# Moving the half-sums from GpSimd to VectorE and reordering VectorE's work in a seven-product feed-forward

## The chip, the cores and the metric

The kernel runs on one core of a Trainium2 chip. The metric is the device time of one execution in microseconds. Engines are named TensorE (PE), VectorE (DVE), ScalarE (ACT), GpSimd (POOL) and SyncE (SP).

## The reference

One layer of an encoder trunk on x of 1 x 512 x 1024 in float32, D_FF = 2816:

```
x = x + 0.5 * swiglu(rms_norm(x, ffn1_norm), ffn1_gate, ffn1_up, ffn1_down)
x = x + hybrid_mixer(rms_norm(x, mix_norm), ...)     # linear attention | differential attention | short conv
x = x + 0.5 * swiglu(rms_norm(x, ffn2_norm), ffn2_gate, ffn2_up, ffn2_down)
return rms_norm(x, final_norm)

swiglu(h, wg, wu, wd) = (silu(h @ wg) * (h @ wu)) @ wd
```

The change touches only the two up projections, `h @ wg` and `h @ wu` of either swiglu.

## The kernel before, in words

x lies transposed in SBUF as 8 tiles `x[:, k, :]` of 128 features x 512 tokens. Each float32 operand is split in two parts, hi (a copy rounded to fp32r, made by ScalarE) and lo (the rest, made by VectorE), and each product is three matmuls: hi by hi, hi by lo, lo by hi (`three`, L497 to L501). The norm's gain is multiplied into the operand; the 1/rms (`rinv`) is applied to the results.

The up projections have 22 pairs of column tiles (gate and up). In `ffn_up` (one call for each feed-forward part, f = 0 and 1) the first PLAIN = 4 pairs are done plainly (`pair(m)`), from weight slabs `raw`, loaded by SyncE and split into `w_hi` and `w_lo` in two slots: slab s + 2m is the gate, s + 2m + 1 the up tile of pair m. `split_hi(s)` (L995) is ScalarE's half, `split_lo(s)` (L1369) VectorE's. In the first part slabs 0 and 1 are handled in pieces at the start, so pair 1 uses slabs 2 and 3, pair 2 slabs 4 and 5.

The other FAST = 18 pairs are "units" v = 2i + b, b = 0, 1 being the buffer. A unit computes the 2 x 2 block product (gate and up columns by two token halves) with seven block products instead of eight. It needs sums of blocks on both sides:
- of the activations, once for each part: S1 to S4 in `s_raw`, made by GpSimd in `activation_sums` (L436 to L447) out of `xg`, the scaled x, which ScalarE writes in `scaled_x` (L1003). They are split into `s_hi` (L1062) and `s_lo` (L1422).
- of the weights, for each unit: T1 = raw + raw_u (GpSimd, L429), T3 (GpSimd, L433), T2 = `t2` (VectorE, L1429), T4 = `t4` (VectorE, L1437), split in three groups `ga`, `gb`, `gc`: hi at L1073, L1080, L1112, lo at L1442, L1447, L1452. The gate tile of a unit is loaded into `raw`, the up tile into `raw_u[:, b]` (L349), which waits for `gc_lo` of two units before.

TensorE's order in a loop step is m1, m2 of unit v, then m4, m3 of unit v - 1, then m6, m5, m7 of unit v (L662 to L667); m7 is the "seventh product", L643. ScalarE takes copies of the bank in which several products add up, `take(q)`, L1088: `snap[0]` after m1, `snap[1]` after m6, `snap[2]` after m7; m7 waits for `snap[1]`. VectorE forms the four quarters of the result from the copies and PSUM: `c11_added` (L1497), `c11_scaled` (L1502), `c21` (L1465), `c12` (L1471), `c22` (L1459), and multiplies them in `gated` (L1479). `silu` of unit v - 1 (L1094) waits for `c11_scaled` and `c21` of unit v - 1. ScalarE's order in a unit (L1100 to L1116) is: `snap[2]` of v - 1, `gb`, split of the next slab, `snap[0]`, `silu` of v - 1, `gc` (L1112), `snap[1]`, `ga` of v + 1.

All queues are in program order, which is written out by hand for each engine; semaphores join them. In the units VectorE's order is the function `unit(i, b, prev, following)`, L1482 to L1512; `prev` is unit v - 1 (missing for v = 0), `following` unit v + 1 (missing for v = 17).

Of the kernel before, what the change touches and what calls it, by code (L numbers as in the profile page):

```python
# [25 lines left out]
ACT = mybir.ActivationFunctionType  # L26
ALU = mybir.AluOpType
AX_X = mybir.AxisListType.X

P = 128  # L30
D = 1024
S = 512
FF = 2816
KT = D // P
# [16 lines left out]
HALF = S // 2  # L51
HK = KT // 2
# [8 lines left out]
S1, S2, S3, S4 = range(4)  # L61
# [62 lines left out]
def half_tokens(c):  # L124
    return slice(c * HALF, (c + 1) * HALF)
# [25 lines left out]
def build_layer(nc, xT, up_w, down_w, t_w, nat_w, out_w, gains, gk_up, gk_bias, gla_gain, diff_gain,  # L151
                lam_qk, rel_bias, conv_w, onehot, decay_mats, level_masks, ident_c, out):
    tvec = nc.dram_tensor("bias_by_distance", (HEADS * COPIES, 5 * P), F32, kind="Internal")
    with ExitStack() as ctx:
        def sb(name, shape, dt=F32, stack=ctx):
            return stack.enter_context(nc.sbuf_tensor(name, shape, dt))

        def sem(name):
            return ctx.enter_context(nc.semaphore(name))
# [8 lines left out]
        with ExitStack() as st:  # L168
            h = sb("h", [P, FT, S], stack=st)
# [32 lines left out]
        with ExitStack() as st:  # L202
# [14 lines left out]
        x = sb("x", [P, KT, S])  # L217
# [3 lines left out]
        ones = sb("ones", [P, P])  # L221
        ident = sb("ident", [P, P])
        gain = sb("gain", [P, 4, KT])
        eps_t = sb("eps_t", [P, 1])
        one_t = sb("one_t", [P, 1])
        root_scrap = sb("root_scrap", [P, 1])
# [24 lines left out]

        start_sq = [sq_sum[:], gate_s[:, 0, :], gate_s[:, 1, :], h[:, FT - 2, :], h[:, FT - 1, :], sq[:], rinv[:],
                    h[:, FT - 3, :]]
        xg = h[:, 5:5 + KT, :]
        s_raw = h[:, 13:21, :].rearrange("p (j a) s -> p j (a s)", a=2).rearrange("p j (q t) -> p j q t", t=HALF)


        h_hi = [h_hi_w[:, kk, :] for kk in (0, 4, 5, 1, 2, 3)] + [h_hi_s[:, kk, :] for kk in range(2 * KT)]
# [30 lines left out]
        t1_ready, t2_ready, t3_ready, t4_ready = (sem(f"t{i}_ready") for i in (1, 2, 3, 4))  # L289
        c11_added, c11_scaled, c21_scaled = sem("c11_added"), sem("c11_scaled"), sem("c21_scaled")  # L290
        c12_done, c22_done = sem("c12_done"), sem("c22_done")
        xg_ready, s_made, s_hi_ready, s_lo_ready = (sem(n) for n in ("xg_ready", "s_made", "s_hi_ready", "s_lo_ready"))
        silu_done, h_ready = sem("silu_done"), sem("h_ready")
        h_hi_ready, h_lo_ready = sem("h_hi_ready"), sem("h_lo_ready")
        start_mm, start_act, start_dve, bias_mm = (sem(n) for n in ("start_mm", "start_act", "start_dve", "bias_mm"))
# [100 lines left out]
        def _(pool):  # L396
# [36 lines left out]
                pool.tensor_tensor(t_raw[:, T3, :], raw_u[:, b, 0:HW], raw_u[:, b, HW:UPW], ALU.add)\  # L433
                    .then_inc(t3_ready, 1)

            def activation_sums(f):  # L436

                a11, a21 = (xg[:, 0:HK, half_tokens(t)] for t in range(2))
                a12, a22 = (xg[:, HK:KT, half_tokens(t)] for t in range(2))
                s1, s2, s3, s4 = (s_raw[:, :, q, :] for q in (S1, S2, S3, S4))  # L440
                pool.wait_ge(xg_ready, KT * (f + 1))
                for n, (out_ap, in0, in1, op) in enumerate((
                        (s1, a22, a21, ALU.subtract), (s3, a11, a21, ALU.subtract), (s2, a11, a22, ALU.add),
                        (s4, a11, a12, ALU.subtract), (s2, a21, s2, ALU.subtract), (s4, s1, s4, ALU.add))):
                    if n >= 4:
                        pool.wait_ge(s_made, 6 * f + n - 1)
                    pool.tensor_tensor(out_ap, in0, in1, op).then_inc(s_made, 1)  # L447

            def unit_sums(f, up0):
                activation_sums(f)  # L450
                for b in range(2):
                    sums(f, up0, b, 0)
                with pool.Fori(1, FAST // 2) as i:
                    for b in range(2):
                        sums(f, up0, b, i)
# [521 lines left out]
        def _(act):  # L977
# [21 lines left out]
                act.activation(xg_hi[:, k, :], x[:, k, :], ACT.Copy, scale=gain[:, gi, bass.ds(k, 1)])\  # L999
                    .then_inc(xg_hi_ready, 1)  # L1000

            def scaled_x(gi, k):
                act.activation(xg[:, k, :], x[:, k, :], ACT.Copy, scale=gain[:, gi, k:k + 1]).then_inc(xg_ready, 1)  # L1003

            def final_square(k):

                act.wait_ge(sq_added, 3 * KT + k)
# [32 lines left out]
            def ffn_up(f, up0):  # L1040
                gi = 2 * f

                def pair(m):
                    s = up0 + 2 * m
                    if m + f and not (m == 1 and f == 0):
                        split_hi(s + 2)
                    if m == 0:
                        if f == 0:
                            split_hi(s + 3)
                        root(2 * f)  # L1050
                        split_hi(s + (3 if f else 4))
                        for k in range(0 if f else HK, KT):
                            scaled_x(gi, k)
                        copy_rms(2 * f)
                    act.wait_ge(gate_scaled, PLAIN * f + m + 1)
                    act.activation(gate_s[:, m % 2, :], gate_s[:, m % 2, :], ACT.Silu).then_inc(silu_done, 1)
                    if m and m < PLAIN - 1:
                        split_hi(s + 3)
                    if m == 2:
                        act.wait_ge(s_made, 6 * (f + 1))  # L1060
                        for j in range(HK):
                            act.activation(s_hi[:, j, :, :], s_raw[:, j, :, :], ACT.Copy).then_inc(s_hi_ready, 1)  # L1062
                    if m == PLAIN - 1:
                        ga(0, 0)
                        gb(0, 0)
# [135 lines left out]
            for k in range(KT):  # L1201
                if k == KT - 1:
                    act.wait_ge(lo_ready, 1)
                act.activation(start_sq[k], x[:, k, :], ACT.Square).then_inc(start_squared if k else sq_added, 1)
            for k in range(HK):
                scaled_x(0, k)

            ffn_up(0, UP1)
            ffn_down(0, DN1, 1)
# [140 lines left out]
        def _(dve):  # L1350
# [43 lines left out]
                last.then_inc(diag_ready, 1)  # L1394

            def ffn_up(f, up0):
                def pair(m):
                    b = m % 2
                    s = up0 + 2 * m
                    if m == 0:  # L1400
                        split_lo(s + (2 if f else 3))
                        invert(2 * f)
                        split_lo(s + (3 if f else 4))
                        dve.wait_ge(rinv_ready, 2 * f + 1)
                    dve.wait_ge(slab_used, s + 1)
                    dve.tensor_tensor(gate_s[:, b, :], ps[:, b, :], rinv[:], ALU.mult).then_inc(gate_scaled, 1)
                    if m > (f == 0):
                        split_lo(s + 2)
                    if m == PLAIN - 1:
                        t2(0, 0)  # L1410
                        t4(0, 0)
                        ga(0, 0)
                        gb(0, 0)
                    dve.wait_ge(slab_used, s + 2)
                    dve.wait_ge(silu_done, FT * f + m + 1)
                    dve.tensor_tensor(h[:, m, :], gate_s[:, b, :], ps[:, 2 + b, :], ALU.mult).then_inc(h_ready, 1)
                    if m and m < PLAIN - 1:
                        split_lo(s + 3)
                    if m == 2:
                        for j in range(HK):  # L1420
                            dve.wait_ge(s_hi_ready, HK * f + j + 1)
                            dve.tensor_tensor(s_lo[:, j, :, :], s_raw[:, j, :, :], s_hi[:, j, :, :], ALU.subtract)\  # L1422
                                .then_inc(s_lo_ready, 1)
# [38 lines left out]
                def c21(i, b):  # L1462
                    v = 2 * i + b
                    dve.wait_ge(m4_done, v + (FAST * f + 1))
                    dve.tensor_tensor(gate_s[:, b, HALF:S], ps[:, A_BANK[b], 0:HALF], rinv[:, HALF:S], ALU.mult)\  # L1465
                        .then_inc(c21_scaled, 1)
# [15 lines left out]
                def unit(i, b, prev, following):  # L1482

                    v = 2 * i + b
                    s = up0 + 2 * PLAIN + b
                    if prev:
                        c22(*prev)
                        ga(i, b)
                        gb(i, b)
                    if following:  # L1490
                        split_lo(s + 1, 2 * i)
                    else:
                        split_lo(s + 2 * i + 1)
                    dve.wait_ge(h_ready, v + (FT * f + PLAIN - 1))
                    dve.wait_ge(snap_ready[0], v + (FAST * f + 1))
                    dve.wait_ge(slab_used, 2 * i + (s + 1))
                    dve.tensor_tensor(gate_s[:, b, 0:HALF], ps[:, C_BANK[b], 0:HALF], snap[:, 0, :], ALU.add)\  # L1497
                        .then_inc(c11_added, 1)
                    if prev:
                        c21(*prev)  # L1500
                    dve.wait_ge(c11_added, v + (FAST * f + 1))
                    dve.tensor_tensor(gate_s[:, b, 0:HALF], gate_s[:, b, 0:HALF], rinv[:, 0:HALF], ALU.mult)\  # L1502
                        .then_inc(c11_scaled, 1)
                    if following:
                        t2(*following)
                    if prev:
                        c12(*prev)
                    if following:
                        t4(*following)
                    gc(i, b)  # L1510
                    if prev:
                        gated(*prev)  # L1512
# [105 lines left out]
            for k in range(1, KT):  # L1618
                dve.wait_ge(start_squared, k)
                dve.wait_ge(sq_added, k)  # L1620
                dve.tensor_tensor(sq_sum[:], sq_sum[:], start_sq[k], ALU.add).then_inc(sq_added, 1)
            dve.wait_ge(start_loaded, 16 * 7)
            dve.tensor_tensor(lamprod[:], lamin[:, 0:4:2], lamin[:, 1:4:2], ALU.mult).then_inc(start_dve, 1)

# [380 lines left out]
```

## Time and profile before

| | us |
|---|---|
| median of 3 runs | 994.16 |
| lowest, highest | 993.59, 996.23 |
| the profiled execution | 994.16 |
| its span | 992.4 |
| TensorE busy | 965.4 |
| VectorE busy | 680.7 |
| ScalarE busy | 443.9 |
| GpSimd busy | 221.8 |

The span runs from the first to the last instruction. A timeline row has the start in us from the span's start, the duration in us, engine, line of kernel.py, operation, output<-inputs, shapes and count; in brackets the idle time of the engine before it and what ended it. The two parts' units run from about 57 to 235 us and from 678 to 855 us.

### The profile page before, as it was taken

To read this page: it belongs to the slowest core of one execution; us is meant where nothing else is said; L and a number is where in the kernel's file an instruction comes from. 1 tells how busy PE (TensorE), PEld (TensorE's weight loads), DVE (VectorE), ACT (ScalarE), POOL (GpSimd) and SP (SyncE) were. 2 spreads that over 40 slices of the span, in tenths; PEclk is the share of its full clock that TensorE was granted. 3 is DMA by queue.
4 is the path that set the end of the run, shared out by engine and by line. 5 is a ranking of instruction groups with operands and counts; after the bars stand their busy time and mean duration, and the time that the engine had idled before them with its cause. 6 is when DMAs were issued, how large, how long until landed. Compare 5 with 4: busy or idle time off the path is not lost. (4 is left out here: it accounts for less than half of the span.)

```text
span 992.4 us, 16632 instructions
## 1 busy us (share of the span) xinstructions
PE 965.4 (97%) x6360; PEld 860.1 (87%) x6360; DVE 680.7 (69%) x1017; ACT 443.9 (45%) x688; POOL 221.8 (22%) x160
## 2 busy tenths in 40 slices
PE   9999999999999999999989999999999999999996
PEld 8789999998888888777978788888999999888885
DVE  5598999996534364775756865459999999653444
ACT  7555554555422223555723233255545555543331
POOL 0732423240012151000102004364242333000002
PEclk9999999999999999999989999999999999999998
DMA  6332322322222244112212123232223232222232
GB/s 202 110 103 93 119 104 107 119 106 69 94 94 96 95 130 136 65 48 65 73 39 65 45 84 103 88 106 106 106 107 116 95 125 88 75 90 89 96 96 85
DMA packets 30638, 95.07 MB, mean 96 GB/s; under 512 B 4112, under 2 KB 7344, under 8 KB 30592
## 3 DMA queue, kind: packets, MB, share of 16 engines
q1 hardware_dynamic: 28400, 90.98, 26.9%
q0 software_dynamic: 896, 2.39, 0.9%
q10 hardware_dynamic: 1296, 1.07, 0.3%
q8 instruction: 31, 0.51, 0.2%
q14 instruction: 15, 0.12, 0.0%
HBM read 92.00 MB, written 2.42 MB: 95 GB/s over the span
## 5 line engine op out<-in xcount | busy, mean ns | idle before, releaser
L1369 DVE TENSOR_TENSOR w_lo<-raw,w_hi 128x1024 fp32r<-128x1024 f32 (+3 forms) x130 | 165.4, 1272 | 167.3 <-ACT w_hi L995 167.2
L995 ACT ACTIVATE w_hi<-raw 128x1024 fp32r<-128x1024 f32 (+3 forms) x130 | 134.2, 1032 | 210.3 <-PE ps L501 210.3
L499 PE MATMUL ps<-xg_hi,w_hi 128*128 128x256 f32 (+1 forms) x552 | 188.7, 342 | 2.0 <-ACT dv L1320 0.8
L501 PE MATMUL ps<-xg_hi,w_lo 128*128 128x256 f32 (+1 forms) x552 | 184.9, 335 | 0.0
L500 PE MATMUL ps<-xg_lo,w_hi 128*128 128x256 f32 (+1 forms) x552 | 184.9, 335 | 0.0
L499 PE MATMUL ps<-s_hi,sum_hi 128*128 128x256 f32 x576 | 159.8, 278 | 4.1 <-ACT snap L1088 4.1
L500 PE MATMUL ps<-s_lo,sum_hi 128*128 128x256 f32 x576 | 159.3, 277 | 0.0
L501 PE MATMUL ps<-s_hi,sum_lo 128*128 128x256 f32 x576 | 159.2, 276 | 0.0
L500 PE MATMUL ps<-h_lo,w_hi 128*128 128x512 f32 x330 | 128.4, 389 | 0.0
L499 PEld LDWEIGHTS ps<-xg_hi,w_hi 128*128 128x128 f32 x552 | 104.8, 190 | 22.1 <-issue 11.3
L429 POOL TENSOR_TENSOR t_raw<-raw,raw_u 128x512 f32<-128x512 f32 x36 | 66.0, 1832 | 226.4 <-DMA raw_u<-up_w 202.3
L501 PEld LDWEIGHTS ps<-xg_hi,w_lo 128*128 128x128 f32 x552 | 104.9, 190 | 11.0
L500 PEld LDWEIGHTS ps<-xg_lo,w_hi 128*128 128x128 f32 x552 | 104.8, 190 | 9.4
L499 PEld LDWEIGHTS ps<-s_hi,sum_hi 128*128 128x128 f32 x576 | 108.3, 188 | 4.9 <-issue 4.9
L500 PEld LDWEIGHTS ps<-s_lo,sum_hi 128*128 128x128 f32 x576 | 108.3, 188 | 0.0
L501 PEld LDWEIGHTS ps<-s_hi,sum_lo 128*128 128x128 f32 x576 | 108.2, 188 | 0.0
L499 PE MATMUL ps<-h_hi_s,w_hi 128*128 128x512 f32 x240 | 93.6, 390 | 0.6 <-DVE h_lo L1537 0.6
L501 PE MATMUL ps<-h_hi_s,w_lo 128*128 128x512 f32 x240 | 93.4, 389 | 0.0
L500 PEld LDWEIGHTS ps<-h_lo,w_hi 128*128 128x128 f32 x330 | 62.0, 188 | 12.5
L1094 ACT ACTIVATE gate_s<-gate_s 128x512 f32<-128x512 f32 x34 | 21.6, 634 | 92.8 <-DVE gate_s L1465 92.8
L1088 ACT ACTIVATE snap<-ps 128x256 f32<-128x256 f32 x108 | 41.1, 381 | 43.3 <-DVE h L1471 24.3
L1429 DVE TENSOR_TENSOR t_raw<-t_raw,raw_u 128x512 f32<-128x512 f32 x36 | 58.6, 1627 | 2.5 <-POOL t_raw L429 2.5
(240 smaller groups left out, 1834.6 us busy)
## 6 DMA issues: line engine op xcount, KB each, us to landing
raw<-up_w SPq DMA_DIRECT2D x50, 512.0 KB, 4.3
raw<-down_w SPq DMA_DIRECT2D x38, 512.0 KB, 3.3
raw_u<-up_w SPq DMA_DIRECT2D x36, 512.0 KB, 3.5
raw<-t_w SPq DMA_DIRECT2D x18, 512.0 KB, 3.3
raw<-out_w SPq DMA_DIRECT2D x8, 512.0 KB, 3.3
raw<-nat_w SPq DMA_DIRECT2D x6, 576.0 KB, 3.8
x<-xT SPq DMA_DIRECT2D x8, 256.0 KB, 5.9
out<-x SPq DMA_DIRECT2D x8, 256.0 KB, 2.2
```

The lines of the kernel that those rows point to most:

```text
L429: pool.tensor_tensor(t_raw[:, T1, :], raw[:, slot(s), 0:HW], raw_u[:, b, 0:HW], ALU.add)\
L499: pe.matmul(out_ap, a[0], b[0], start=first, stop=False, skip_group_check=resumed)
L500: pe.matmul(out_ap, a[0], b[1], start=False, stop=False, skip_group_check=resumed)
L501: return pe.matmul(out_ap, a[1], b[0], start=False, stop=last, skip_group_check=resumed)
L995: act.activation(dst, raw[:, slot(s), 0:w], ACT.Copy).then_inc(hi_ready, 1)
L1088: act.activation(snap[:, q, :], ps[:, bank[b], 0:HALF], ACT.Copy).then_inc(snap_ready[q], 1)
L1094: act.activation(gate_s[:, b, :], gate_s[:, b, :], ACT.Silu).then_inc(silu_done, 1)
L1369: dve.tensor_tensor(lo, raw[:, slot(s), 0:w], hi, ALU.subtract).then_inc(lo_ready, 1)
L1429: dve.tensor_tensor(t_raw[:, T2, :], t_raw[:, T1, :], raw_u[:, b, HW:UPW], ALU.add)\
```

## The change

1. The scaled copy of x is cut to its first four tiles, now called `a1`, which ScalarE writes after the `silu` of pair 0; the second four are no longer written. GpSimd's `activation_sums` is gone. VectorE makes S1 to S4 itself, in `s_operands`, ten instructions called in pair 1 after the split of that pair's third slab; those that need the second four tiles multiply x by the gain (or by `neg_gain`, a new negated copy) as they go.
2. In the first part slab 4 is no longer split in pair 0, ahead of `copy_rms` on ScalarE and behind `invert` on VectorE, but in pair 1, like in the second part.
3. In a unit VectorE runs `t2` of the following unit ahead of `c11_scaled` and of the former unit's `c21`.

```diff
-        xg = h[:, 5:5 + KT, :]
-        s_raw = h[:, 13:21, :]...
+        a1 = h[:, 8:12, :]
+        s_raw = h[:, 12:20, :]...
@@ GpSimd
-            def activation_sums(f):
...
-                pool.wait_ge(xg_ready, KT * (f + 1))
-                for n, (out_ap, in0, in1, op) in enumerate((
-                        (s1, a22, a21, ALU.subtract), (s3, a11, a21, ALU.subtract), (s2, a11, a22, ALU.add),
-                        (s4, a11, a12, ALU.subtract), (s2, a21, s2, ALU.subtract), (s4, s1, s4, ALU.add))):
...
             def unit_sums(f, up0):
-                activation_sums(f)
@@ ScalarE
                 def pair(m):
                     s = up0 + 2 * m
-                    if m + f and not (m == 1 and f == 0):
+                    if m + f:
                         split_hi(s + 2)
                     if m == 0:
                         if f == 0:
                             split_hi(s + 3)
                         root(2 * f)
-                        split_hi(s + (3 if f else 4))
-                        for k in range(0 if f else HK, KT):
-                            scaled_x(gi, k)
+                        if f:
+                            split_hi(s + 3)
                         copy_rms(2 * f)
                     act.wait_ge(gate_scaled, PLAIN * f + m + 1)
                     act.activation(gate_s[:, m % 2, :], gate_s[:, m % 2, :], ACT.Silu).then_inc(silu_done, 1)
                     if m and m < PLAIN - 1:
                         split_hi(s + 3)
+                    if m == 0:
+                        for j in range(HK):
+                            act.activation(a1[:, j, :], x[:, j, :], ACT.Copy, scale=gain[:, gi, j:j + 1])\
+                                .then_inc(a1_ready, 1)
                     if m == 2:
-                        act.wait_ge(s_made, 6 * (f + 1))
+                        act.wait_ge(s_made, HK * (f + 1))
@@ ScalarE, start
-            for k in range(HK):
-                scaled_x(0, k)
@@ VectorE
+                def s_operands():
+                    for j in range(HK):
+                        dve.wait_ge(a1_ready, HK * f + j + 1)
+                        dve.scalar_tensor_tensor(s_raw[:, j, S1, :], x[:, HK + j, HALF:S], gain[:, gi, HK + j:HK + j + 1],
+                                                 a1[:, j, HALF:S], ALU.mult, ALU.subtract).then_inc(s_diff, 1)
+                    dve.tensor_tensor(s_raw[:, :, S3, :], a1[:, :, 0:HALF], a1[:, :, HALF:S], ALU.subtract)
+                    dve.wait_ge(s_diff, (HK + 1) * f + HK)
+                    dve.scalar_tensor_tensor(s_raw[:, :, S2, :], s_raw[:, :, S1, :], -1.0, a1[:, :, 0:HALF],
+                                             ALU.mult, ALU.subtract).then_inc(s_diff, 1)
+                    dve.wait_ge(s_diff, (HK + 1) * (f + 1))
+                    for j in range(HK):
+                        dve.scalar_tensor_tensor(s_raw[:, j, S4, :], x[:, HK + j, 0:HALF],
+                                                 neg_gain[:, gi, HK + j:HK + j + 1], s_raw[:, j, S2, :],
+                                                 ALU.mult, ALU.subtract).then_inc(s_made, 1)
                 def pair(m):
...
                     if m == 0:
                         split_lo(s + (2 if f else 3))
                         invert(2 * f)
-                        split_lo(s + (3 if f else 4))
+                        if f:
+                            split_lo(s + 3)
...
-                    if m > (f == 0):
+                    if m:
                         split_lo(s + 2)
...
                     if m and m < PLAIN - 1:
                         split_lo(s + 3)
+                    if m == 1:
+                        s_operands()
@@ VectorE, unit
                         .then_inc(c11_added, 1)
-                    if prev:
-                        c21(*prev)
+                    if following:
+                        t2(*following)
                     dve.wait_ge(c11_added, v + (FAST * f + 1))
                     dve.tensor_tensor(gate_s[:, b, 0:HALF], gate_s[:, b, 0:HALF], rinv[:, 0:HALF], ALU.mult)\
                         .then_inc(c11_scaled, 1)
-                    if following:
-                        t2(*following)
                     if prev:
+                        c21(*prev)
                         c12(*prev)
@@ VectorE, start
+            dve.wait_ge(gain_loaded, 16)
+            dve.tensor_scalar(neg_gain[:], gain[:], -1.0, None, ALU.mult)
```

## Rows read from the trace of the kernel before

**Rows 1.** The page's busy shares, and TensorE's waits: total us, times, longest.

```profile
PE 965.4 (97%) x6360; PEld 860.1 (87%) x6360; DVE 680.7 (69%) x1017; ACT 443.9 (45%) x688; POOL 221.8 (22%) x160
...
PE ps L499 <- ACT snap L1088: 5.2, 7, 1.6
```

**Rows 2.** Share table: stretch, its length, busy times, granted clock, DMA share, GB/s.

```profile
97.69:107.45 9.76, 9.76 (x86) 1.00 0.29 107
...
34.23:45.13 10.90, 10.90 (x48) 1.00 0.29 104
...
72.00:87.00 15.00, 13.12 (x103) 12.05 (x102) 13.62 (x22) 6.24 (x10) 5.01 (x3) 1.00 0.22 71
```

**Rows 3.** Timeline of VectorE in one unit of the first part.

```profile
98.53 0.42 DVE L1459 SCALAR_TENSOR_TENSOR h<-ps,snap 128x256 f32 x1 [0.74 <-ACT snap L1088]
...
100.60 1.22 DVE L1369 TENSOR_TENSOR w_lo<-raw,w_hi 128x1024 fp32r<-128x1024 f32 x1
...
102.20 0.42 DVE L1465 TENSOR_TENSOR gate_s<-ps,rinv 128x256 f32<-128x256 f32 x1
102.54 0.72 DVE L1502 TENSOR_TENSOR gate_s<-gate_s,rinv 128x256 f32<-128x256 f32 x1
103.18 1.78 DVE L1429 TENSOR_TENSOR t_raw<-t_raw,raw_u 128x512 f32<-128x512 f32 x1
...
105.82 1.21 DVE L1452 TENSOR_TENSOR sum_lo<-raw_u,sum_hi 128x1024 fp32r<-128x1024 f32 x1
```

**Rows 4.** Timelines of ScalarE and of GpSimd around the same unit.

```profile
97.97 0.38 ACT L1088 ACTIVATE snap<-ps 128x256 f32<-128x256 f32 x1 [0.32 <-PE ps L501]
...
102.72 0.63 ACT L1094 ACTIVATE gate_s<-gate_s 128x512 f32<-128x512 f32 x1 [2.62 <-DVE gate_s L1465]
103.57 1.06 ACT L1112 ACTIVATE sum_hi<-raw_u 128x1024 fp32r<-128x1024 f32 x1 [0.23 <-PE ps L501]
105.39 0.39 ACT L1088 ACTIVATE snap<-ps 128x256 f32<-128x256 f32 x1 [0.75 <-DVE h L1471]
...
100.92 2.05 POOL L429 TENSOR_TENSOR t_raw<-raw,raw_u 128x512 f32<-128x512 f32 x1 [6.35 <-DMA raw_u<-up_w]
102.93 1.48 POOL L433 TENSOR_TENSOR t_raw<-raw_u 128x512 f32<-128x512 f32 x1
111.00 1.66 POOL L429 TENSOR_TENSOR t_raw<-raw,raw_u 128x512 f32<-128x512 f32 x1 [6.59 <-DMA raw_u<-up_w]
```

**Rows 5.** Timeline of TensorE: the first matmul of that unit's seventh product.

```profile
106.09 0.28 PE L499 MATMUL ps<-s_hi,sum_hi 128*128 128x256 f32 x1
```

**Rows 6.** Timelines of GpSimd, VectorE, ScalarE and TensorE around unit 1's seventh product.

```profile
71.82 1.28 POOL L433 TENSOR_TENSOR t_raw<-raw_u 128x512 f32<-128x512 f32 x1
...
71.89 1.76 DVE L1429 TENSOR_TENSOR t_raw<-t_raw,raw_u 128x512 f32<-128x512 f32 x1 [1.31 <-POOL t_raw L429]
73.58 0.41 DVE L1471 SCALAR_TENSOR_TENSOR h<-ps,snap 128x256 f32<-128x256 f32 x1
...
74.08 0.38 ACT L1088 ACTIVATE snap<-ps 128x256 f32<-128x256 f32 x1 [2.15 <-DVE h L1471]
...
76.35 0.39 ACT L1088 ACTIVATE snap<-ps 128x256 f32<-128x256 f32 x1 [0.94 <-PE ps L501]
...
74.61 0.36 PE L499 MATMUL ps<-s_hi,sum_hi 128*128 128x256 f32 x1 [1.54 <-ACT snap L1088]
```

**Rows 7.** Timelines of ScalarE and TensorE around slab 4, both parts.

```profile
28.13 2.55 ACT L1003 ACTIVATE h<-x,gain 128x512 f32<-128x512 f32 x4
...
32.70 0.63 ACT L1056 ACTIVATE gate_s<-gate_s 128x512 f32<-128x512 f32 x1
...
34.23 0.47 PE L499 MATMUL ps<-xg_hi,w_hi 128*128 128x512 f32 x1 [0.73 <-issue]
...
656.38 0.47 PE L499 MATMUL ps<-xg_hi,w_hi 128*128 128x512 f32 x1 [0.28 <-DVE w_lo L1369]
```

**Rows 8.** Share table of a stretch in the mixer.

```profile
504.00:508.00 4.00, 4.00 (x15) 3.70 (x12) 1.46 (x2) 0.00 (x0) 0.00 (x0) 0.50 0.02 4
```

More of the change, by code:

```diff
@@ L223, in build_layer @@
         gain = sb("gain", [P, 4, KT])
+        neg_gain = sb("neg_gain", [P, 4, KT])
         eps_t = sb("eps_t", [P, 1])
@@ L253, in build_layer @@
                     h[:, FT - 3, :]]
-        xg = h[:, 5:5 + KT, :]
-        s_raw = h[:, 13:21, :].rearrange("p (j a) s -> p j (a s)", a=2).rearrange("p j (q t) -> p j q t", t=HALF)
+        a1 = h[:, 8:12, :]
+        s_raw = h[:, 12:20, :].rearrange("p (j a) s -> p j (a s)", a=2).rearrange("p j (q t) -> p j q t", t=HALF)
         h_hi = [h_hi_w[:, kk, :] for kk in (0, 4, 5, 1, 2, 3)] + [h_hi_s[:, kk, :] for kk in range(2 * KT)]
@@ L291, in build_layer @@
         c12_done, c22_done = sem("c12_done"), sem("c22_done")
-        xg_ready, s_made, s_hi_ready, s_lo_ready = (sem(n) for n in ("xg_ready", "s_made", "s_hi_ready", "s_lo_ready"))
+        a1_ready, s_diff, s_made, s_hi_ready, s_lo_ready = (sem(n) for n in (
+            "a1_ready", "s_diff", "s_made", "s_hi_ready", "s_lo_ready"))
         silu_done, h_ready = sem("silu_done"), sem("h_ready")
@@ L434, in sums @@
                     .then_inc(t3_ready, 1)
-            def activation_sums(f):
-                a11, a21 = (xg[:, 0:HK, half_tokens(t)] for t in range(2))
-                a12, a22 = (xg[:, HK:KT, half_tokens(t)] for t in range(2))
-                s1, s2, s3, s4 = (s_raw[:, :, q, :] for q in (S1, S2, S3, S4))
-                pool.wait_ge(xg_ready, KT * (f + 1))
-                for n, (out_ap, in0, in1, op) in enumerate((
-                        (s1, a22, a21, ALU.subtract), (s3, a11, a21, ALU.subtract), (s2, a11, a22, ALU.add),
-                        (s4, a11, a12, ALU.subtract), (s2, a21, s2, ALU.subtract), (s4, s1, s4, ALU.add))):
-                    if n >= 4:
-                        pool.wait_ge(s_made, 6 * f + n - 1)
-                    pool.tensor_tensor(out_ap, in0, in1, op).then_inc(s_made, 1)
             def unit_sums(f, up0):
-                activation_sums(f)
                 for b in range(2):
@@ L1000, in operand_hi @@
                     .then_inc(xg_hi_ready, 1)
-            def scaled_x(gi, k):
-                act.activation(xg[:, k, :], x[:, k, :], ACT.Copy, scale=gain[:, gi, k:k + 1]).then_inc(xg_ready, 1)
             def final_square(k):
@@ L1396, in ffn_up @@
             def ffn_up(f, up0):
+                gi = 2 * f
+                def s_operands():
[12 more added lines that the diff above has]
+                                                 ALU.mult, ALU.subtract).then_inc(s_made, 1)
                 def pair(m):
```

## The prediction

> **What bounds the kernel now.** I read the page's busy shares first: TensorE is busy for 965.4 of 992.4 us [rows 1]. The waits of TensorE come next. They are few, and the largest kind in total is 5.2 us over 7 waits for `snap`, the copy that ScalarE takes of a PSUM half [rows 1]. So the order of the other engines costs nothing while it stays inside the cover that TensorE gives it, and what an edit can win is small: at most the few waits named here. What it can lose is not small, because 36 units (18 in each feed-forward part) run in one rhythm: a delay that repeats in each unit is multiplied. The third view is the share table of one unit: 9.76 us, all of it TensorE, at full clock [rows 2]. The fourth is the timeline of the same unit on each engine [rows 3 to 5], which shows how much cover is left. The seventh product of unit v (line 643) waits for `snap[1]`. ScalarE's copy starts at 105.39 and takes 0.39, so it ends at 105.78; the product starts at 106.09 [rows 4, 5]. The reader is to see 0.3 us of slack there, and no more.
>
> **Part 1, the order inside a unit (DVE lines 1499 to 1505).** No instruction is added. `t2` of the next unit moves ahead of `c11_scaled` and `c21` of the former one. What matters is when `t2` can start: it needs T1, which GpSimd makes after `raw_u` has landed. GpSimd starts T1 at 100.92, after 6.35 us idle for that DMA. T1 takes 2.05 us there against T3's 1.28 undisturbed [rows 4, 6], for the same shape: it stands until VectorE's `split_lo`, begun at 100.60 and ended at 101.82, is over [rows 3]. T1 ends at 102.97 and T3 starts at once (102.93 by the record). Before, VectorE had `c21` at 102.20 and `c11_scaled` at 102.54 done in the time in which T1 was not there yet [rows 3]. With the new order it stands at `t2` through that time, and both come after it. How long is `t2` then? Where it is released by T1 directly, T3 has started 0.07 us ahead of it (71.82 against 71.89), and `t2` takes 1.76, T3's 1.28 and its own work; the next instruction starts 1.69 after it [rows 6].
>
> Who waits for `c21`? `silu` of the former unit, and behind it in ScalarE's queue the copy to `sum_hi` (line 1112), then the `snap[1]` copy, then the seventh product. Before, `silu` started at 102.72, 0.10 after `c21`'s end [rows 3, 4]. That closes a ring of one unit, counted from the start of the copy of line 1112:
> - this copy takes 1.06 (rows 4), and a following instruction of the same engine starts some 0.08 before the end of the former (`c21` to `c11_scaled`, 0.34 for a 0.42, rows 3): `snap[1]` copy at 0.98, its end at 1.37;
> - seventh product 0.15 later, as 74.08 + 0.38 to 74.61 shows [rows 6]: 1.52;
> - from there to the `snap[2]` copy 1.74 (74.61 to 76.35, rows 6): 3.26;
> - to `c22` 0.56 (97.97 to 98.53, rows 3, 4): 3.82; to `split_lo` 2.07 (98.53 to 100.60, rows 3): 5.89;
> - to T1's end 2.37 (100.60 to 102.97, rows 3, 4): 8.26; to `c11_scaled` 0.04 + 1.69: 9.99; to `c21` 0.34: 10.33; its end and `silu`'s start 0.52: 10.85; `silu` 0.63 less 0.08: 11.40, where the same copy of the next unit starts.
>
> So the ring is 11.40 us long against TensorE's 9.76: 1.64 more in each unit, which TensorE spends before the seventh product. Is T1's DMA a longer way? `raw_u` is asked for after `gc`. `gc` starts at 105.82 and takes 1.21; T1 of the unit after starts at 111.00, 3.97 later [rows 3, 4]. In the ring `gc` ends at 0 + 1.11 + 1.21 = 2.3, T1 could start at 6.3, and `split_lo` holds it until 7.0. The DMA is hidden with 0.7 to spare.
>
> How many units? `t2(following)` stands ahead of `c21(prev)` where a unit has both: v = 1 to 16, sixteen in each part. In the first, `c11_scaled` starts at 73.58 instead of before `t2`, `c21` at 73.92, `silu` 74.44, the copy 74.99, `snap[1]` 75.97, the product at 76.50 instead of 74.61 [rows 6]: 1.9. The other fifteen at 1.64 are 24.6. The last unit (v = 17) has no `t2`: its `c21` comes in time again and TensorE is the bound, but what was lost is not won back, as TensorE had no idle time to give. Sum: 2 x 26.5 = 53.0 us. Bounds of the step: below, `t2` waits for T1 but goes ahead of T3 (rival A); above, every handover is 0.1 longer than taken (ten of them in the ring): 32 more. I take the middle, as its handovers are measured in rows of the same instructions.
>
> **Part 2, slab 4 in the first part.** Before, slab 4 was split ahead of the root-mean-square copy. Now it is split in pair 1, behind pair 0's `silu` and the four new `a1` copies. `silu` starts at 32.70 and takes 0.63; the four copies have the shape of those of line 1003, 2.55 for four [rows 7]. So: 33.25 + 2.47 = 35.72; `split_hi(4)` 1.05, 36.77; `split_lo(4)` 1.22 (the shape of rows 3), 38.0 and a handover: 38.1. TensorE started slab 4 at 34.23 [rows 7]. Cost: 3.9 us. Bounds: at least 2.9, if `silu` comes 1 us sooner because the scaled copies ahead of it are gone, at most 5 with every handover longer. The second part always split this slab late, behind its product, and is not touched by this.
>
> **Part 3, the sums S1 to S4.** GpSimd loses six instructions of 128x1024 in each part, ScalarE four of its eight scaled copies. VectorE gains ten: eight of 128x256 and two of 128x1024. By the nearest rows (0.34 start to start for 256 elements, 1.22 for 1024, rows 3) that is 8 x 0.34 + 2 x 1.14 = 5.0 us, with a bound above of 10 x 1.22 = 12.2. They stand behind slab 5's split in pair 1. Queued behind them is `gate_s` of pair 2 and slab 6's split, wanted at pair 3's start. Pair 2 keeps TensorE busy for 10.9 us meanwhile (48 matmuls, rows 2). In the first part VectorE goes on from 38.0 with `h` and slab 5 (0.6 and 1.14), 39.8; the sums end at 44.8, `gate_s` and slab 6 at 46.7, and TensorE wants slab 6 at 38.1 + 10.9 = 49.0: 2.3 spare. In the second part slab 5's split begins with pair 2: 1.06 + 1.22 + 5.0 + 0.6 + 1.2 = 9.1 of 10.9: 1.8 spare. So nothing at 5.0; at 12.2 about 5 us would be late in each part. Gains: in the second part VectorE's slab 4 split came 0.28 us late by the record [rows 7] as the GpSimd sums slowed it, and the matmul behind it took 0.47. That goes: -0.4. No more, since `s_lo` further on is paced by T1 and T3 as before. `neg_gain` is one instruction of 128x32, early in the start, where VectorE then stands for ScalarE's root anyway: nothing.
>
> The Trainium skill, Perfetto Trace Analysis, section Optimizing Scalar/DVE Operations, says that GpSimd and VectorE share an SBUF read port, so that moving work between the two may not help. By it the -0.4 would be 0 and the sum 0.4 higher.
>
> **Sum.** 992.4 (span) + 53.0 + 3.9 - 0.4 = 1048.9, and 1.8 around the span (the profiled run is at 994.16, the median of the three runs too): 1050.7 us.
>
> **Rivals.**
> - A: VectorE's `t2` and what follows it go ahead of T3. Then `t2` costs 0.6 and not 1.73, the ring is 10.3, 0.54 per unit, 32 x 0.54 = 17 and the 3.5 of the start: 1015. For it: T3 and `c11_scaled` met before, and the latter won (0.72 instead of 0.41, rows 3). Against: it was queued before T3; `t2` comes after [rows 6]. The Trainium skill, SBUF — State Buffer, section SBUF: two separate sides, says that whoever starts first of the two engines has the shared port pair for its whole instruction; by that rule T3 is first, and the trace agrees (71.82 before 71.89). Chance 0.10.
> - B, not slower: the chain from `t2` to the seventh product is covered. It decides at T1's end: if T1 ended 1.4 us sooner, before `c11_added`, VectorE would not stand, and with the waits for `snap` gone (5.2 us, rows 1) and the start's loss of 3.5 it would be 992. For it: GpSimd is freer. Against: T1 waits for a DMA that itself waits for `gc`, and the slack is 0.3. Chance 0.04.
> - C: TensorE's clock drops in the new idle time. It does fall in this kernel: from 504 to 508 the granted clock was 0.50, the 1.2 GHz level [rows 8]. A wait of 1.54 at 74.61 left it at full clock (rows 6; the table shows 1.00 for 72 to 87, rows 2), so 1.6 in 11.4 should as well. If such a stretch of 4 us at half clock came in each of the 32 rings, it would cost up to 2 us in each: 1051 to 1115. The Trainium skill, TensorE: Matmul & The Clock Gate, Part 1, has the half clock as the default that sustained activity lifts; by it the idle times could tell. Chance 0.05.
> - D: the unit chain is as forecast, but the sums on VectorE take twice the estimate: 1050.7 + up to 10 = 1060. Chance 0.06.
>
> **Numbers.** The forecast has 0.75. Its own range is 1042 to 1060 (0.3 per unit to either side). With A partly in between, the range is 1034 to 1062; A's 1015, B and most of C are left out. 0.3%, 3 us, is about what a measurement can tell from no change: faster 0.02, same 0.02, slower 0.96.
>
> **What would show it.** Right: in units 1 to 16 TensorE idle some 1.6 us before each seventh product, released by the `snap` copy of line 1112's successor; units 11.4 us apart; `c21` and `c11_scaled` right behind a `t2` of 1.8 us; unit 17 without the wait; TensorE starting slab 4 near 38.1. Wrong: units still at 9.76 (B), at 10.3 with T3 behind `c21` (A), products of 256 columns above 0.2 us apart (C), slab 6 late (D).

## The result and the profile after

The changed kernel takes 1047.85 us (median of 4 runs, 1046.56 to 1049.59) against 993.94 before: 5.4% slower, ratio 1.0539 with a 95% interval of 1.0516 to 1.0561. The forecast was 1050.7. The profiled execution took 1046.59 us with a span of 1044.8, 52.4 more than before.

Lines of the changed kernel are some 2 to 14 away from those quoted so far. In the views below `t2` is L1436, `c11_scaled` L1509, `c21` L1472, `c12` L1478, `c22` L1466, the copy of group `gc` L1100, `silu` L1082, the `snap` copies L1076, T1 L431, T3 L435, slab splits L983 and L1355.

The page's busy shares and, behind them, TensorE's waits answer to [rows 1] (waited for: us in total, times, longest):

```profile
PE 974.4 (93%) x6360; PEld 864.2 (83%) x6360; DVE 682.0 (65%) x1038; ACT 428.5 (41%) x680; POOL 183.7 (18%) x148
```

```profile
PE ps L487 <- ACT snap L1076: 44.3, 35, 3.2
PE ps L487 <- DVE w_lo L1355: 4.6, 1, 4.6
```

The reader is to see that no engine is busier than before in a way that matters: VectorE 682 us instead of 681, ScalarE and GpSimd less. TensorE's 974 instead of 965 is no more work: its 6360 matmuls are the same, and part of the 9 us is a stretch at half clock, shown below. What grew is one kind of wait, TensorE for the `snap` copy, from 5.2 us in 7 waits to 44.3 in 35, and one new single wait of 4.6 us for a slab's lo half.

The share table of two units in a row answers to [rows 2] (stretch, its length, TensorE's busy time, granted clock, DMA share, GB/s):

```profile
107.49:118.81 11.32, 10.08 (x86) 1.00 0.27 93
118.81:130.05 11.24, 10.06 (x86) 1.00 0.28 93
```

These two units are 11.32 and 11.24 us apart instead of 9.76, at full clock. Over units 2 to 16 the average is 11.24 in both parts.

The timelines of one unit, VectorE, then ScalarE, GpSimd and TensorE, answer to [rows 3 to 6]:

```profile
97.01 0.42 DVE L1466 SCALAR_TENSOR_TENSOR h<-ps,snap 128x256 f32 x1 [0.80 <-ACT snap L1076]
...
99.09 1.22 DVE L1355 TENSOR_TENSOR w_lo<-raw,w_hi 128x1024 fp32r<-128x1024 f32 x1
100.22 0.41 DVE L1504 TENSOR_TENSOR gate_s<-ps,snap 128x256 f32<-128x256 f32 x1
101.48 1.76 DVE L1436 TENSOR_TENSOR t_raw<-t_raw,raw_u 128x512 f32<-128x512 f32 x1 [0.85 <-POOL t_raw L431]
103.17 0.41 DVE L1509 TENSOR_TENSOR gate_s<-gate_s,rinv 128x256 f32<-128x256 f32 x1
103.51 0.41 DVE L1472 TENSOR_TENSOR gate_s<-ps,rinv 128x256 f32<-128x256 f32 x1
...
104.01 0.64 ACT L1082 ACTIVATE gate_s<-gate_s 128x512 f32<-128x512 f32 x1 [5.43 <-DVE gate_s L1472]
104.55 1.04 ACT L1100 ACTIVATE sum_hi<-raw_u 128x1024 fp32r<-128x1024 f32 x1
105.50 0.36 ACT L1076 ACTIVATE snap<-ps 128x256 f32<-128x256 f32 x1
...
99.69 1.76 POOL L431 TENSOR_TENSOR t_raw<-raw,raw_u 128x512 f32<-128x512 f32 x1 [8.22 <-DMA raw_u<-up_w]
101.41 1.29 POOL L435 TENSOR_TENSOR t_raw<-raw_u 128x512 f32<-128x512 f32 x1
...
106.00 0.36 PE L487 MATMUL ps<-s_hi,sum_hi 128*128 128x256 f32 x1 [1.18 <-ACT snap L1076]
```

The chain can be read off without a gap. VectorE stands 0.85 us until T1 is there (99.69 + 1.76 = 101.45), `t2` then takes 1.76 with T3 beside it, `c21` is at 103.51 and ends at 103.92, `silu` starts at 104.01, the `gc` copy at 104.55, `snap[1]` at 105.50, and the seventh product at 106.00. ScalarE idles 5.43 us before `silu`; before it was 2.62 [rows 4]. TensorE had started its last matmul of the fifth product at 104.55, so the step to the next is 1.45 instead of 0.11.

The last timeline is TensorE's at slab 4, which answers to [rows 7]:

```profile
32.94 0.39 PE L489 MATMUL ps<-xg_hi,w_lo 128*128 128x512 f32 x1
37.96 0.77 PE L487 MATMUL ps<-xg_hi,w_hi 128*128 128x512 f32 x1 [4.63 <-DVE w_lo L1355]
38.52 0.63 PE L488 MATMUL ps<-xg_lo,w_hi 128*128 128x512 f32 x1
38.95 0.63 PE L489 MATMUL ps<-xg_hi,w_lo 128*128 128x512 f32 x1
```

and this is the share table of the 4 us that follow:

```profile
38.00:42.00 4.00, 4.00 (x10) 0.50 0.70 214
```

Slab 4 starts 3.7 us later than before. Behind it the matmuls stand 0.43 us apart instead of 0.23: the granted clock is 0.50, the 1.2 GHz level, for 4 us. It had fallen inside the wait, as the table of the whole stretch shows:

```profile
33.40:35.40 2.00, 0.00 (x0) 0.99 0.00 0
35.40:42.20 6.80, 4.24 (x10) 0.50 0.44 137
```

By 42.75 TensorE is 5.7 us behind the kernel before, 3.7 of it from the wait and 1.95 from the clock. The clock was not in the sum.

Where the 52.4 us are, from the start of unit 0's last product and of the following ones, in both traces: 5.2 us are lost by unit 0 of the first part (3.7 at slab 4 and 1.95 by the clock behind it, less 0.2 of a wait that went and 0.2 at the first unit's start, which follows pair 3 more closely); 23.8 from there to unit 17; -0.3 between the parts; 23.7 in the units of the second part.

### The profile page after: what moved, and what is told of

Its sections match the earlier page's. It is cut to its first block and busy times, and to the rows that moved or that the text cites. A ratio compares the mean times of both kernels' runs of the same rounds, so it can differ in the third digit from the quotient of the medians.

```text
span 1044.8 us, 16633 instructions
## 1 busy us (share of the span) xinstructions
PE 974.4 (93%) x6360; PEld 864.2 (83%) x6360; DVE 682.0 (65%) x1038; ACT 428.5 (41%) x680; POOL 183.7 (18%) x148
## 5 line engine op out<-in xcount | busy, mean ns | idle before, releaser
L1355 DVE TENSOR_TENSOR w_lo<-raw,w_hi 128x1024 fp32r<-128x1024 f32 (+3 forms) x130 | 160.7, 1236 | 168.3 <-ACT w_hi L983 168.2
L983 ACT ACTIVATE w_hi<-raw 128x1024 fp32r<-128x1024 f32 (+3 forms) x130 | 134.1, 1032 | 214.5 <-PE ps L489 214.5
L487 PE MATMUL ps<-s_hi,sum_hi 128*128 128x256 f32 x576 | 162.5, 282 | 43.3 <-ACT snap L1076 43.2
L431 POOL TENSOR_TENSOR t_raw<-raw,raw_u 128x512 f32<-128x512 f32 x36 | 66.8, 1856 | 356.2 <-DMA raw_u<-up_w 332.6
L1082 ACT ACTIVATE gate_s<-gate_s 128x512 f32<-128x512 f32 x34 | 21.5, 633 | 183.0 <-DVE gate_s L1472 183.0
L1436 DVE TENSOR_TENSOR t_raw<-t_raw,raw_u 128x512 f32<-128x512 f32 x36 | 60.3, 1676 | 28.3 <-POOL t_raw L431 28.3
L1459 DVE TENSOR_TENSOR sum_lo<-raw_u,sum_hi 128x1024 fp32r<-128x1024 f32 x36 | 44.1, 1224 | 26.1 <-ACT sum_hi L1100 26.1
```

What stands on the lines that cost most here:

```text
L431: pool.tensor_tensor(t_raw[:, T1, :], raw[:, slot(s), 0:HW], raw_u[:, b, 0:HW], ALU.add)\
L487: pe.matmul(out_ap, a[0], b[0], start=first, stop=False, skip_group_check=resumed)
L983: act.activation(dst, raw[:, slot(s), 0:w], ACT.Copy).then_inc(hi_ready, 1)
L1082: act.activation(gate_s[:, b, :], gate_s[:, b, :], ACT.Silu).then_inc(silu_done, 1)
L1355: dve.tensor_tensor(lo, raw[:, slot(s), 0:w], hi, ALU.subtract).then_inc(lo_ready, 1)
L1436: dve.tensor_tensor(t_raw[:, T2, :], t_raw[:, T1, :], raw_u[:, b, HW:UPW], ALU.add)\
```

## Experiments

All kernels were timed against the kernel before on the same chip (993.7 to 993.9 us).

**Edit 3 alone.** The kernel before, with only the order inside the unit changed:

```diff
                         .then_inc(c11_added, 1)
-                    if prev:
-                        c21(*prev)
+                    if following:
+                        t2(*following)
                     ...c11_scaled...
-                    if following:
-                        t2(*following)
                     if prev:
+                        c21(*prev)
                         c12(*prev)
```

> The kernel before with edit 3 alone (t2 ahead of c11_scaled and c21 in each unit). Theory (the ring of one unit through T1, t2, c21, silu, the copy of line 1112 and the snap copy): units 11.28 us apart as in the changed kernel, 1.5 us of TensorE idle before each seventh product in units 1 to 16, 48 us above the kernel before: 1042. Rival (the units are slow because the activation sums or the later slab 4 put VectorE behind for good): units at 9.76, time within 3 us of before.

Measured: 1044.06 us, ratio 1.0507 (1.049 to 1.0524). The share table of a stretch of one unit:

```profile
107.49:118.81 11.32, 10.05 (x87) 1.00 0.26 93
```

TensorE's seventh products are 11.2 and 11.3 us apart in turn. The slow units come from this edit alone; it carries 50.1 of the 53.9 us, 2 more than expected. Part of the 50.1 is TensorE's clock, which this trace shows at half for 3.4 us around the end of the 2.85 us wait before unit 1's seventh product (started at 75.67):

```profile
75.10:78.50 3.40, 2.83 (x13) 0.50 0.22 48
```

The step from unit 1's seventh product to unit 2's is 14.6 us here and 13.3 in the changed kernel, whose own wait there, of 3.2 us, left the clock at full.

**All but edit 3.** The changed kernel with the old order inside the units, the reverse of the diff above.

> The changed kernel with the old order inside the units. Theory: units at 9.76; what is left is slab 4's wait of 3.9 us, the half clock after it (about 2 us) and -0.4 in the second part: 999 to 1000. Rival (slab 4's loss is hidden by later slack): 994.

Measured: 997.81 us, ratio 1.0038 (1.0024 to 1.0053). It is 3.9 us above before, less than the 5 to 6 expected, and clear of no loss. 50.1 and 3.9 add up to the whole. In its trace slab 4 starts 3.4 us later than in the kernel before, the clock falls again behind it (0.68 of full speed over 38 to 42 us; 1.4 us lost), and by unit 1's seventh product the loss is 4.4 us; the rest of the difference lies between and in the second part, where 1 us came back by its unit 0, against 0.4 expected.

**Slab 4 split early again.** The former kernel, and slab 4 split in pair 0 like in the kernel before, so that of the change only the move of the sums is left:

```diff
-                    if m + f:
+                    if m + f and not (m == 1 and f == 0):
                         split_hi(s + 2)
...
-                        if f:
-                            split_hi(s + 3)
+                        split_hi(s + (3 if f else 4))
...and likewise for split_lo on VectorE
```

> The changed kernel with the old order inside the units and slab 4 split in pair 0 again, so that only the sums have moved from GpSimd to VectorE. Theory: the sums on VectorE are hidden, 993.4 to 994.2, that is 0 to 0.6 below before, and full clock from 34 to 42. Rival (five more microseconds of VectorE make slab 6 late in both parts): 996 to 1004.

Measured: 991.31 us, ratio 0.9971 (0.996 to 0.9982), 2.6 us faster than before. Both theories missed: the sums are not only hidden, they pay. So edit 2 costs 6.5 us (997.8 less 991.3; 5.8 between the two traces). Part of the gain can be read from VectorE and GpSimd in the first part:

```profile
47.34 4.63 DVE L1427 TENSOR_TENSOR s_lo<-h,s_hi 128x1024 fp32r<-128x1024 f32 x4
...
51.65 1.47 POOL L431 TENSOR_TENSOR t_raw<-raw,raw_u 128x512 f32<-128x512 f32 x1 [50.63 <-DMA raw_u<-up_w]
```

In the kernel before the same four `s_lo` took 6.84 us, as T1 and T3 fell on them from 48.34. Here slab 6's split comes later (44.30 instead of 41.09), the slabs behind it are asked for later, and T1 starts at 51.65, when `s_lo` is nearly done. The 0.32 us wait before unit 0's sixth product is gone and the one before unit 1's seventh is 0.4 shorter. In the second part `s_lo` still takes 6.83, and only slab 4's late split is won. The mixer between was 0.5 us shorter as well, which the change does not touch; I have no cause for that.

**Only `c21` back ahead of `t2`.**

```diff
+                    if prev:
+                        c21(*prev)
                     if following:
                         t2(*following)
                     ...c11_scaled...
                     if prev:
-                        c21(*prev)
                         c12(*prev)
```

> The changed kernel with c21 alone put back ahead of t2; c11_scaled and c12 stay behind it. Theory (c21 is the one that silu of the former unit waits for, c11_scaled is not wanted before the next unit): units at 9.76 to 9.9, 1000 to 1004. Rival (the ring runs through c11_scaled): units at 11.0 or more, above 1035.

Measured: 1000.87 us, ratio 1.007 (1.0055 to 1.0085). One instruction of 0.41 us, moved back, recovers 47 of the 50 us. `c11_scaled`, which still stands behind `t2`, is not on the way. Against the kernel with the whole old order 3.1 us are left; in the traces the units lose 0.7 us against it in the first part and 0.9 in the second; `c12` now has both `t2` and `c11_scaled` in front, which uses up the 0.3 us of slack. Where the rest is I have not located.

**T3 behind `t2`.** The changed kernel with one more wait on GpSimd:

```diff
+                pool.wait_ge(t2_ready, v + (FAST * f + 1))
                 pool.tensor_tensor(t_raw[:, T3, :], raw_u[:, b, 0:HW], ...
```

> The changed kernel, GpSimd's T3 waiting for t2 of the same unit, so that t2 no longer stands behind T3. Theory (the ring holds 1.1 us of T3): t2 takes 0.7, the ring shrinks from 11.28 to about 10.2, 16 sixteenths twice at 1.1 less: 1012 to 1018. Rival (the ring is set by the DMA of raw_u or by ScalarE alone): units stay at 11.3, 1045 to 1048.

Measured: 1016.1 us, ratio 1.0225 (1.0205 to 1.0246). VectorE and GpSimd in a unit:

```profile
133.72 0.69 DVE L1437 TENSOR_TENSOR t_raw<-t_raw,raw_u 128x512 f32<-128x512 f32 x1 [0.84 <-POOL t_raw L431]
134.33 0.42 DVE L1510 TENSOR_TENSOR gate_s<-gate_s,rinv 128x256 f32<-128x256 f32 x1
134.66 0.42 DVE L1473 TENSOR_TENSOR gate_s<-ps,rinv 128x256 f32<-128x256 f32 x1
...
134.49 1.41 POOL L436 TENSOR_TENSOR t_raw<-raw_u 128x512 f32<-128x512 f32 x1 [0.81 <-DVE t_raw L1437]
```

`t2` takes 0.69 and its successor starts 0.61 after it, where it was 1.69: 1.08 us out of the ring, and the units are 10.2 us apart, 1.04 less. This is what rival A would have looked like: 1016 against its 1015. T3's share of the loss is 32 of the 54 us, by the medians. In this trace TensorE's clock is at half for 10 us around the end of the 2.76 us wait before unit 1's seventh product (started at 80.70):

```profile
80.10:90.20 10.10, 9.50 (x36) 0.50 0.28 104
```

From unit 1's seventh product to unit 2's it is 15.65 us, where the changed kernel's 13.32 less the 1.04 would be 12.3: an estimated 3.4 us went to the clock.

**`silu` behind the `snap[1]` copy.** The changed kernel with ScalarE's order altered:

```diff
                     if prev:
-                        silu(*prev)
                         act.wait_ge(m3_done, v + FAST * f)
                     ...gc copy...
                     take(1, i, b, A_BANK, m6_done, c12_done)
+                    if prev:
+                        silu(*prev)
```

> The changed kernel, ScalarE taking silu of the former unit behind the snap[1] copy instead of ahead of the copy of line 1112's place. Theory (c21 reaches the seventh product only through ScalarE's queue): the ring leaves c21 and silu and goes on through c12 and the snap copy, 10.2 to 10.4, so 1012 to 1020. Rival (c21 or c11_scaled holds TensorE directly): 11.3, 1048.

Measured: 1011.65 us, ratio 1.0176 (1.0159 to 1.0193), just below the expected span of 1012 to 1020. VectorE's and ScalarE's rows of one unit:

```profile
133.74 0.41 DVE L1473 TENSOR_TENSOR gate_s<-ps,rinv 128x256 f32<-128x256 f32 x1
134.07 0.41 DVE L1479 SCALAR_TENSOR_TENSOR h<-ps,snap 128x256 f32 x1
...
132.31 1.06 ACT L1099 ACTIVATE sum_hi<-raw_u 128x1024 fp32r<-128x1024 f32 x1 [3.49 <-PE ps L489]
134.58 0.39 ACT L1076 ACTIVATE snap<-ps 128x256 f32<-128x256 f32 x1 [1.21 <-DVE h L1479]
134.86 0.62 ACT L1082 ACTIVATE gate_s<-gate_s 128x512 f32<-128x512 f32 x1
```

VectorE's order is as bad as in the changed kernel, `c21` as late; but the `gc` copy no longer stands behind `silu`, and `snap[1]` now follows `c12` by 0.1. Units are 10.1 us apart. So `c21` held TensorE only through ScalarE's queue, and the next way round, by `c12`, is 1.1 us shorter.

**Clock kept up.** The changed kernel with the old unit order, and spare matmuls while TensorE waits for slab 4:

```diff
+                    if m == 2 and f == 0:
+                        for _ in range(14):
+                            pe.matmul(ps[:, 6, 0:P], ones[:], ones[:], start=True, stop=True)
                     last = product(g, b, KT * phase if first else None)
```

> The changed kernel with the old unit order (997.8) and 14 spare matmuls of ones by ones into an unused bank ahead of slab 4, in the time in which TensorE waits for it. Theory (the 4 us at half clock behind the wait cost 1.8 to 2 us, and come from the idle time): full clock from 38 to 42, 995.8 to 996.3. Rival (the clock falls for another reason, or the loss is hidden later): 997.8.

Measured: 996.95 us (995.35 to 997.16), against 997.81 (997.55 to 998.67) without them, between the 996.3 of the theory and the 997.8 of the rival. By the times alone the step is too small to be told apart: the ratios are 1.0031 (1.0018 to 1.0044) and 1.0038 (1.0024 to 1.0053). The trace tells it:

```profile
33.60 3.36 PE L565 MATMUL ps<-ones 128*128 128x128 f32 x28 [0.77 <-DVE h L1424]
37.37 0.50 PE L487 MATMUL ps<-xg_hi,w_hi 128*128 128x512 f32 x1 [0.41 <-DVE w_lo L1358]
37.71 0.40 PE L488 MATMUL ps<-xg_lo,w_hi 128*128 128x512 f32 x1
```

and the share table behind it, first of this kernel, then of the one without the spare matmuls:

```profile
38.00:42.00 4.00, 4.00 (x19) 1.00 0.80 238
```

```profile
38.00:42.00 4.00, 4.00 (x13) 0.68 0.76 242
```

These rows, in which the first counts 28 matmuls for the 14 of the kernel, are to be held against the 4.63 us wait above: slab 4 is as late, but TensorE had work in between, and the clock stays at 1.00, with 19 matmuls in those 4 us instead of 13. The mean granted clock is 0.991 or 0.992 in all five executions of this kernel and 0.989 or 0.990 in the four without the spare matmuls. At unit 0's last product this kernel is 1.65 us ahead of the one without the spare matmuls, 0.3 of it from an earlier start of slab 4; the other 1.4 are what the clock had cost there.

**A version that beats both.** The kernel of the third experiment (sums on VectorE, slab 4 early, old unit order), with `c12` ahead of `t2`:

```diff
                     if prev:
                         c21(*prev)
                     ...c11_scaled...
-                    if following:
-                        t2(*following)
                     if prev:
                         c12(*prev)
+                    if following:
+                        t2(*following)
```

> The kernel with slab 4 split early and the old unit order (991.3), and c12 ahead of t2 as well. Theory (c12 is wanted for the snap[1] copy; in unit 1 it stands behind a t2 that waits for T1, and in the other units T3 holds t2 up anyway): the wait of 1.4 to 1.5 us before unit 1's seventh product goes in both parts, units stay at 9.76, 988.0 to 989.5. Rival (c12 then waits for the third product and pushes t2 back, unit after unit): 991 or more.

Measured: 988.34 us (987.85 to 989.04), ratio 0.9948 (0.9934 to 0.9961): 5.4 us faster than the kernel before, 59.5 faster than the changed one. VectorE and ScalarE in unit 1:

```profile
69.36 0.43 DVE L1476 SCALAR_TENSOR_TENSOR h<-ps,snap 128x256 f32<-128x256 f32 x1 [0.24 <-PE ps L489]
70.30 1.77 DVE L1434 TENSOR_TENSOR t_raw<-t_raw,raw_u 128x512 f32<-128x512 f32 x1 [0.52 <-POOL t_raw L431]
...
70.72 0.39 ACT L1075 ACTIVATE snap<-ps 128x256 f32<-128x256 f32 x1 [0.25 <-PE ps L489]
```

TensorE's waits for `snap` in the whole run:

```profile
PE ps L487 <- ACT snap L1075: 1.5, 3, 0.6
```

and the share table of one unit:

```profile
104.37:114.13 9.76, 9.76 (x86) 1.00 0.30 107
```

`c12` is done at 69.79, before VectorE stands for T1, where before it came after `t2` [rows 6]. The copy waits for TensorE's sixth product alone, and the wait of 1.5 us before the seventh, which the kernel before had in both parts, is gone. The units stay at 9.76.

## Why the prediction was right, and where it was off, step by step

- **The ring.** Forecast 11.40 us, measured 11.24 on average. Its links as forecast and as the unit above has them: `gc` copy to seventh product 1.52, measured 1.45; to `snap[2]` 1.74, measured 1.77; `c22` to `split_lo` 2.07 and 2.08; `split_lo` to T1's end 2.37 and 2.36; `t2` to its successor 1.69 and 1.69; `c21` to `silu` 0.52 and 0.50. The order of T3 and `t2` (the choice against rival A) held: GpSimd's T3 starts 0.07 ahead, as in [rows 6]. The last two experiments on the ring show two of its parts: 1.08 us are T3, and the way to TensorE runs through `silu` and the `gc` copy. That `split_lo` holds up T1 is read from durations only (T1 takes 1.76 beside it, T3 of the same shape 1.29); no run took it out of the ring.
- **The count.** Units 1 to 16 wait, unit 17 does not: its seventh product starts 9.86 us after that of unit 16, and the loss of 29 us stays. Right in both parts.
- **The first of them.** Forecast 1.9 each, measured 1.64 and 1.46. The other fifteen came to 22.1 instead of 24.6. Together the term was 53.0 and measured 47.5, 10% too high: 0.1 to 0.2 us too much in each ring, spread over several handovers.
- **Slab 4.** Forecast a start at 38.1 and 3.9 us; measured 37.96 and 3.7. But the term was sized as a wait alone. The idle time took TensorE's clock to half, and the 4 us behind the wait cost 1.95 more. That the idle time is the cause is what the spare matmuls show. The clock was in the list of rivals, but for the units, and not for the one long wait. With all that hangs on it, edit 2 is worth 6.5 us by the runs, not 3.9; wait and clock are 5.7 of it in the changed kernel's trace and 4.8 in that of the old unit order, and the rest is not located.
- **The sums on VectorE.** Forecast 5.0 us, measured 5.6 (39.46 to 45.1), inside the 10.9 of pair 2: in the first part `gate_s` still waits 0.56 us for TensorE behind them, in the second slab 6's lo half is ready 1.2 us before it is wanted. The cover held. The gain was under-sized: -0.4 forecast, -2.6 measured where the sums move alone. The statement that failed is "no more, since `s_lo` is paced by T1 and T3 as before": in the first part T1 moved away from `s_lo`. The forecast's doubt, that moving work from GpSimd to VectorE may bring nothing, did not come true here.
- The errors have both signs: 5.5 us too much in the units, and 1.95 left out for the clock. They leave the sum 4.1 us high against the profiled span (1048.9 against 1044.8) and 2.9 in the median. That the number is nearer than its largest term is luck.

Rival A was refuted by the row of T3, and its price roughly confirmed by experiment, with slab 4 and the clock dearer than it had them. B and D are refuted: no unit at 9.76 among 1 to 16, slab 6 in time. C did not come as it was put, in each unit: none of the 29 waits of 1.0 to 1.3 us in the changed kernel's trace took the clock down. It did come near the first units of a part. In the trace of edit 3 alone and in that of T3 behind `t2` the clock fell around waits of 2.85 and 2.76 us, and in that of `silu` behind the copy around one of 1.95:

```profile
710.50:713.90 3.40, 3.40 (x18) 0.50 0.47 166
```

In the first two an estimated 1.3 and 3.4 us of the loss are therefore the clock's and not the ring's. The changed kernel was executed five times: three executions with a mean granted clock of 0.989 took 1046.6 to 1047.4 us, two with 0.982 took 1048.3 and 1049.6. Where the clock fell in the executions without a trace is not known.

## What to carry to other kernels

Where every engine runs a written order in one loop, an instruction that may have to stand (here `t2`, for a sum that waits for a DMA) belongs behind all that others wait for and that is already possible; find who waits for what by following the shortest slack, here 0.3 us, round the loop until it closes on itself. Where that ring is longer than the work of the busiest engine, as here 11.2 against 9.76 us, its length is the price of a unit. And a wait of TensorE of some microseconds may have to be priced with a half-speed stretch behind it: here that came to 1.4 and 1.95 us behind the wait of 4.6.

## What the runs showed of the hardware that was not expected

- A wait of 4.6 us on TensorE was followed by about 4 us at half clock (matmul steps of 0.43 us instead of 0.23). In the same trace 29 waits of 1.0 to 1.3 us, one in each unit, one of 1.8 and two of 2.95 and 3.2 left it at full clock; in other kernels' traces waits of 2.85, 2.76 and 1.95 us did not. The length of the one wait does not decide it alone. With 3.4 us of small matmuls put into the long one it stayed at full clock as well.
- `t2` behind a T3 that started 0.07 us ahead takes 1.76 us, and without T3 0.69: the two instructions, which both read two operands from SBUF, ran nearly one after the other here, in 31 of the 36 units. The Trainium skill, SBUF — State Buffer, section SBUF: two separate sides, describes the pair of ports that the two share as held by one of them for its whole instruction; by that rule the one that starts first decides, and the traces agree: making T3 wait took 1.08 us out of `t2` in each unit.
